# The residual of the output projection: one engine's two passes split over three engines

### What is the reference?

```python
def _layernorm(x, g, b):
    xf = x.astype(jnp.float32)
    mu = jnp.mean(xf, axis=-1, keepdims=True)
    var = jnp.mean(jnp.square(xf - mu), axis=-1, keepdims=True)
    return ((xf - mu) * lax.rsqrt(var + LN_EPS) * g.astype(jnp.float32) + b.astype(jnp.float32)).astype(x.dtype)

xp = _layernorm(jnp.concatenate([meta, x_prompt], axis=1), ln0_g, ln0_b)
...
    mix = jnp.concatenate([o_a, y_b], axis=-1) @ w_o
    h = _layernorm(ALPHA * x + mix, ln1_g, ln1_b)
    ff = (jax.nn.silu(h @ w_gate) * (h @ w_up)) @ w_down
    out = _layernorm(ALPHA * h + ff, ln2_g, ln2_b)
```

### What was edited?

ScalarE now normalises each residual tile in place (scale and bias per row; `mvs` keeps ALPHA times the negative mean times the reciprocal deviation instead of the negative mean). VectorE multiplies the tile by the weight row, in one pass of an ordinary two-input instruction. GpSimd adds the bias row, in two parts per tile, `(t, 0)` being the first 512 columns (1024 for tile 8) and `(t, 1)` the rest: all first parts of tiles 0 to 6 and 8, then their second parts, then both parts of tile 7. The last loads of `w_o` and the first of the feed-forward weights, which GpSimd issues too, stand between and behind these additions. The additions of the second column block wait for the second part.

```diff
+RES_PARTS = [(t, 0) for t in RES_ORDER[:8]] + [(t, 1) for t in RES_ORDER[:8]] + [(7, 0), (7, 1)]
+
+
+def res_cols(t, part):
+
+    mid = 1024 if t == 8 else 512
+    return (mid, 2048) if part else (0, mid)
...
-                    act(mvs[:R, t - 9, 1:2], sm_[q][:R, 3:4], AF.Copy).then_inc(ln_mo.sem)
+                    act(mvs[:R, t - 9, 1:2], sm_[q][:R, 1:2], AF.Copy, scale=ALPHA).then_inc(ln_mo.sem)
...
+            for t in RES_ORDER:
+                R = OWN_TILES[t][1]
+                e.wait_ge(ld_r[t], 16)
+                act(resid[t][:R], resid[t][:R], AF.Identity, scale=mvs[:R, t, 0:1], bias=mvs[:R, t, 1:2]).then_inc(r_n.sem)
...
                 if n == 0:
-                    e.wait_ge(r_b.sem, r_b.at[t])
+                    e.wait_ge(r_b.sem, r_b.at[(t, 0)])
+                elif n == (2 if t == 8 else 1):
+                    e.wait_ge(r_b.sem, r_b.at[(t, 1)])
...
             def resid_in(t):
                 R = OWN_TILES[t][1]
-                rs = resid[t][:R]
-                e.wait_ge(ld_r[t], 16)
-                fused(rs, rs, mvs[:R, t, 1:2], lnA[:R], ALU.add, ALU.mult).then_inc(r_g.sem)
-                e.wait_ge(r_g.sem, r_g.at[t])
-                fused(rs, rs, mvs[:R, t, 0:1], lnB[:R], ALU.mult, ALU.add).then_inc(r_b.sem)
+                e.wait_ge(r_n.sem, r_n.at[t])
+                tensor(resid[t][:R], resid[t][:R], lnA[:R], ALU.mult).then_inc(r_g.sem)
...
             e.wait_ge(ld_B, 16)
             scalar(lnB, lnB, ALPHA, ALU.mult).then_inc(ln_sc)
             e.wait_ge(ld_A, 16)
-            e.wait_ge(ln_sc, 1)
...
+            def resid_bias(t, part):
+                R = OWN_TILES[t][1]
+                a0, a1 = res_cols(t, part)
+                e.wait_ge(r_g.sem, r_g.at[t])
+                e.tensor_tensor(out=resid[t][:R, a0:a1], in0=resid[t][:R, a0:a1], in1=lnB[:R, a0:a1], op=ALU.add).then_inc(r_b.sem)
...
-            load_units(U_WO + 3, U_GROWN)
+            load_units(U_WO + 3, U_WO + 6)
+            e.wait_ge(ln_sc, 1)
+            for t, part in RES_PARTS[:13]:
+                resid_bias(t, part)
+            load_units(U_WO + 6, U_WO + 7)
+            for t, part in RES_PARTS[13:]:
+                resid_bias(t, part)
+            load_units(U_WO + 7, U_GROWN)
...
-            e.wait_ge(r_b.sem, r_b.at[7])
+            e.wait_ge(r_b.sem, r_b.at[(7, 1)])
```

More of the change, by code:

```diff
@@ L468, in build_nc @@
         ld_r = [sem("ld_r%d" % i) for i in range(9)]
-        r_g = sig("r_g", RES_ORDER); r_b = sig("r_b", RES_ORDER)
+        r_n = sig("r_n", RES_ORDER); r_g = sig("r_g", RES_ORDER); r_b = sig("r_b", RES_PARTS)
         wo_fm = sig("wo_fm", range(N_WO)); wo_ad = sig("wo_ad", WO_ADDS)
```

### What does the profiler show before the change?

How to read it: one execution, slowest core, us unless ns; L and a number is a source line. 1 busy time by engine, 2 the same in 40 slices (tenths; PEclk the granted TensorE clock), 3 DMA queues, 4 the chain that set the end, 5 groups by cost and what they waited for, 6 DMA issues and landing times.

```text
span 1923.4 us, 28259 instructions; the slowest of 8 cores (1917.2 to 1923.4 us)
## 1 busy us (share of the span) xinstructions
PE 1779.5 (93%) x10913; PEld 1010.0 (53%) x10913; DVE 931.6 (48%) x1384; ACT 401.7 (21%) x746; POOL 230.9 (12%) x172
## 2 busy tenths in 40 slices
PE   4899876999999997977999999999999999999984
PEld 2454543666666653435646464656565655556632
DVE  5993366544444439494053636351515243342169
ACT  1443453333333310035100000000000000000022
POOL 1000110111111110012600000000000000000025
PEclk9999988999999999988999999999999999999988
DMA  7731964788888789535468686866546456465423
GB/s 157 182 133 17 83 57 42 65 75 76 74 77 74 60 206 188 88 29 60 69 97 126 118 141 122 140 113 87 67 65 88 55 77 79 57 85 61 71 66 142
DMA packets 286123, 176.58 MB, mean 92 GB/s; under 512 B 142875, under 2 KB 275155, under 8 KB 280981
## 3 DMA queue, kind: packets, MB, share of 16 engines
q0 software_dynamic: 245504, 115.35, 53.1%
q1 hardware_dynamic: 40193, 59.01, 10.2%
q10 hardware_dynamic: 296, 0.41, 0.1%
HBM read 272.14 MB, written 17.97 MB: 151 GB/s over the span
## 4 chain that ended last, share of the span: by engine, by line
PE 82%; DVE 8%; issue 5%; ACT 2%; DMA 1%; DVEq 0%; ACTq 0%; POOLq 0%; SPq 0%
PE ps L719 18%; PE ps L801 17%; PE ps L804 17%; PE ps L841 15%; PE ps L535 6%; DVE arC L1178 3%; PE ps L760 2%; PE ps L702 2%; DVE arC L1170 2%; DVE arC L1213 1%; PE ps L653 1%; ACT arC L854 1%; DVE stn L1458 1%; PE ps L520 1%; DMA misc<-ln_b 1%
## 5 line engine op out<-in xcount | busy, mean ns | idle before, releaser
L719 PE MATMUL ps<-arB,slots 128*128 128x363 bf16 (+1 forms) x2304 | 377.7, 320 | 4.4 <-ACT arC L854 4.4
L1170 DVE TENSOR_TENSOR arA<-misc,ps 128x363 bf16<-128x363 f32 x132 | 70.4, 533 | 543.4 <-ACT misc L854 543.4
L719 PEld LDWEIGHTS ps<-arB,slots 128*128 128x128 bf16 x2304 | 222.9, 99 | 134.8 <-issue 15.8
L1170 DVE TENSOR_TENSOR arC<-arC,ps 128x512 f32<-128x512 f32 x320 | 217.9, 685 | 90.8 <-PE ps L841 65.4
L854 ACT ACTIVATE misc<-ps 128x363 f32<-128x363 f32 (+4 forms) x151 | 73.0, 483 | 866.6 <-PE ps L804 859.3
L841 PE MATMUL ps<-slots,arA 128*128 128x512 bf16 (+1 forms) x1008 | 232.8, 381 | 1.8 <-DVE arC L1170 0.8
L801 PE MATMUL ps<-arB,slots 128*128 128x363 bf16 (+1 forms) x1296 | 219.5, 324 | 10.0 <-ACT arB L854 10.0
L804 PE MATMUL ps<-arB,slots 128*128 128x363 bf16 (+1 forms) x1200 | 197.9, 318 | 0.0
L801 PEld LDWEIGHTS ps<-arB,slots 128*128 128x128 bf16 x1296 | 127.3, 99 | 88.5 <-issue 17.7
L841 PE MATMUL ps<-arA 128*128 128x512 bf16 (+1 forms) x576 | 143.3, 380 | 16.7 <-DMA slots<-w_down 10.0
L841 PEld LDWEIGHTS ps<-slots,arA 128*128 128x128 bf16 (+1 forms) x1008 | 92.2, 99 | 119.0 <-issue 17.5
(11 more groups left out here) (177 smaller groups left out, 1680.6 us busy)
## 6 DMA issues: line engine op xcount, KB each, us to landing
slots<-w_in POOLq DMA_DIRECT2D x55, 512.0 KB, 10.0
arC<-xo SPq DMA_DIRECT2D x16, 1024.0 KB, 8.5
slots<-w_down POOLq DMA_DIRECT2D x14, 1024.0 KB, 11.6
slots<-w_gate POOLq DMA_DIRECT2D x13, 1024.0 KB, 17.8
slots<-w_up POOLq DMA_DIRECT2D x12, 1024.0 KB, 13.0
arA<-w_up POOLq DMA_DIRECT2D x9, 1024.0 KB, 13.9
arC<-xp SPq DMA_DIRECT2D x8, 1024.0 KB, 8.1
arA<-w_gate POOLq DMA_DIRECT2D x8, 1024.0 KB, 19.0
```

Source lines behind the costliest of these rows:

```text
L719: ins = e.matmul(ps[:, gi, 0:c1 - c0], lhsT=wv[:, k, :], rhs=xnT[:, k, c0:c1], start=(k == 0), stop=(k == KC - 1))
L1170: return e.tensor_tensor(out=out, in0=in0, in1=in1, op=op)
```

### How long did it take before?

| | before |
|---|---|
| median time, us | 1925.69 |
| profiled execution, us | 1925.03 |
| its span on the slowest core, us | 1923.4 |
| granted TensorE clock, all 8 cores | 0.970 to 0.975 |
| TensorE busy | 1779.5 us (93%) |
| VectorE busy | 931.6 us (48%) |
| ScalarE busy | 401.7 us (21%) |
| GpSimd busy | 230.9 us (12%) |
| output projection on TensorE | 709 to 818 us of the span |

### What was expected?

VectorE was taken to pace TensorE in the output projection until tile 7's addition; ending at 775.8 us, it releases the sixteenth unit 2 us earlier, less half to one us for the restart: gain 1 us, 1924.6 us, range 1919.5 to 1931.

### Did it help?

The edit hardly moved the run time (+0.3%).

The changed kernel takes 1931.47 us against 1926.0 us before (medians; for the same kernel before the change the first three runs had given 1925.69). The ratio is 1.003, with a 95% interval of 1.0017 to 1.0043: slower by a small amount that is clear of the noise, and above the predicted range (1919.5 to 1931). Some executions of a kernel fall into a slower state of the chip: the medians are over all executions, the ratios over the others alone.

What follows compares the result with a forecast made beforehand.

Steps and rivals of the forecast that it cites:

- Where the limit lies: Output projection: VectorE paces TensorE until tile 7's product is added at 777.8 us; everything behind follows the sixteenth unit.
- The work moved: Residual tiles: VectorE loses 9 x 2.35 = 21 us; per tile, ScalarE gains about 2.0 us, GpSimd 4.53 us.
- The first quarters (1.15 us) keep up: GpSimd's first parts of the residual tiles, 1.15 us each, keep pace with multiplications ending at 725.6, 727.9, .
- About 775: GpSimd, after its half tile at 746.9 and parts of 3.4 us, reaches this time with tile 7's 1.15 us piece.
- The ninth unit at about 737 without its wait: TensorE in the output projection: the ninth unit starts at about 737 us, without its 6.2 us wait.
- The restart at the low clock: TensorE before the sixteenth unit idles some 14 us instead of 3.0; its low-clock restart lasts half to one us longer.
- The way to the other side: GpSimd's small pieces take a quarter longer; last addition at 783 us, kernel 1932 us; chance of slower 0.02.

### Why was the prediction wrong?

A gain of 1 us was forecast, to 1924.6 us, and the kernel lost 5.5. The main cause: GpSimd's additions and VectorE's multiplications, both with their inputs in SBUF, did not run at the same time but one after the other, and the change put them side by side, where the prediction gave each its own length. GpSimd's first pieces took 3.27 us each instead of 1.15, and the multiplication of tile 7, whose product releases the sixteenth unit of the output projection, took 11.40 us instead of 2.28. That unit started 5.2 us later than before in the mean of the cores. With GpSimd kept as busy by memsets that read nothing, the same multiplication took 2.28 us and the kernel 1926.59 us instead of 1931.47.

The Trainium skill, page "SBUF — State Buffer", section "Who interferes with whom", states this rule: a VectorE instruction with two SBUF inputs contends with a GpSimd instruction that reads SBUF, not with one that only writes it, and the loser blocks for a whole instruction. On which instructions contend, the traces here agree: 11.40 us beside additions, 2.28 beside memsets; and VectorE's additions from PSUM, with one SBUF input, took 0.69 us beside GpSimd's additions. On how long the loser blocks they differ: at tile 7 VectorE was blocked for three GpSimd additions in a row, 9.1 us, and not for one. At GpSimd's first pieces it was one instruction each way.

Point by point:

- **Where the limit lies: right.** The prediction said that VectorE paces TensorE there, that the sixteenth unit of the projection sets the rest, and that what follows is moved with it. In the kernel before, the changed one, and the changed one with memsets in place of the additions, with the first part of tile 7 moved ahead, and with the bias addition back on VectorE, the mean start of that unit was 776.6, 781.9, 776.3, 772.7 and 775.9 us, and the mean span 1920.3, 1927.5, 1921.7, 1917.9 and 1920.2 us.
- **The work moved: right in the engines' own times.** ScalarE's pass took 2.10 us (2.0 reckoned) and was never waited for at tile 7: it was done at 760.9 us, and the multiplication was issued at 768.8. The multiplication alone takes 2.28 (2.3 reckoned), and 1536 columns on GpSimd 3.41 where they ran undisturbed (3.4 reckoned).
- **"The first quarters (1.15 us) keep up": wrong, and the first failed step.** These are GpSimd's additions to the first 512 columns of each tile, beside VectorE's multiplications, and the sum had no term for one engine blocking the other. They took 3.27 us each, since each had to wait for the multiplication of the next tile, which in turn waited for the one before it. GpSimd's half of tile 8 ended at 751.1 us, where 746.9 had been predicted. With seven unblocked pieces each would have ended before the next product was there, as the 1.6 us memset pieces did, whose half of tile 8 was done at 746.9.
- **"About 775" for GpSimd's first part of tile 7: wrong by two terms.** GpSimd had finished the parts ahead of tile 7 at 778.0 instead of 773.9: 4.1 us, handed down from the first quarters. Then it had to wait until 780.3 for a multiplication that had been issued 11.5 us before: 2.3 us more. The sum, 6.4 us, is nearly the whole distance between the predicted start of the sixteenth unit (776) and the measured one (782.5). Of the 9.1 us for which the multiplication was blocked, only 2.3 lay on the path in this order, because GpSimd would not have come to tile 7 before 778.0 anyway. With tile 7's first part moved ahead of three second parts, both terms stayed (GpSimd still waited 2.31 us), but the 9.1 us of those three additions no longer lay on the path, and the unit started at 773.65.
- **The ninth unit at about 737 without its wait: the start right, the rest without effect on the end.** It started at 737.1, but waited 1.4 us and then 4.3 us for two pieces of its weights. Before the change TensorE came to the second of these only at 746.3 us and did not wait. The fifteenth unit was still done 13 us before the sixteenth could start.
- **The restart at the low clock: right in kind, short in size.** TensorE idled 14.6 us in the mean of the cores (some 14 reckoned). Half to one us was put on the restart, and the stretch from the sixteenth unit to the statistics behind the projection took 41.9 us instead of 40.3 in the mean of the cores, 1.6 more. In the kernel with memsets, TensorE waited 8.5 us there on the slowest core and the stretch took 41.7: this is most of why its spans are 1.4 us above those of before, although its sixteenth unit starts 0.3 us earlier.
- **The way to the other side** was named, GpSimd's small pieces beside VectorE's passes, with 1932 us, and the measured time is close to that, but by luck. It was sized as a slowing of GpSimd's work by a quarter. Instead seven small pieces took 2.8 times as long, the parts of 1536 columns were not slowed at all (3.41 us), and VectorE was blocked too.

### What carries over to other kernels?

Two engines that shut each other out do the work of one. Before work is moved from VectorE to GpSimd, look at which VectorE instructions will run beside it: those with one input in PSUM were not disturbed here, those with two inputs in SBUF were shut out for whole instructions, and both sides lengthened. If the pair must work side by side, let GpSimd come to the tile that the critical path needs before its leftovers, so that its leftovers don't lie on the path; one entry moved in a list was worth 10.3 us here and made the change a gain of 0.23% over the kernel before. And a wait that is taken away may uncover another: behind 6.2 us of waiting for VectorE lay 5.7 us of waiting for weights, which here cost nothing in the end.

### What did the runs show of the hardware?

**Back-to-back GpSimd instructions kept VectorE out for all of them.** On all eight cores the profile has the multiplication of tile 7 begin 0.15 to 0.18 us ahead of the first of three GpSimd additions, and yet it ended some 2.2 us after the third, 11.4 us after its start. Between 725.89 and 748.75 the additions of 512 columns also stood without a gap, and yet there the two took turns, one instruction each: the product for each addition was made only while the addition before it was under way, and was ready 1.1 us before that one ended. From kernel after, the timelines at the end of that stretch:

```profile
745.43 3.32 POOL L1666 TENSOR_TENSOR arC<-arC,misc 128x512 f32<-128x512 f32 x1
747.54 2.00 DVE L1184 TENSOR_TENSOR arC<-arC,ps 128x512 f32<-128x512 f32 x3
748.71 2.36 POOL L1666 TENSOR_TENSOR rsamp<-rsamp,misc 64x1024 f32<-64x1024 f32 x1
751.01 3.45 POOL L1666 TENSOR_TENSOR arC<-arC,misc 128x1536 f32<-128x1536 f32 x1
```

The 512 columns that begin at 745.43 take 3.32 us because VectorE's multiplication of tile 8 (744.86, 2.75 us) holds them up; the 1536 columns at 751.01, with only additions from PSUM on VectorE, take 3.45. Why the earlier start didn't win at tile 7, and why no turn came there, isn't settled by these runs. The start itself is uncertain: the profile has the multiplication begin at 768.76, 0.09 us before VectorE's instruction ahead of it ends (768.16 and 0.69 us), and that leaves 0.06 us to GpSimd's start at 768.91.

**A blocked instruction shows as a busy one.** Neither the waits nor the idle times name this: what shows it is one form of instruction with two lengths, 2.28 and 11.40 us on VectorE, 1.26 and 3.27 us for 512 columns on GpSimd.

**A long wait costs TensorE more than its length.** The granted clock in windows of 6 us around the start of the sixteenth unit; kernel before:

```profile
core 1: us, PE busy (x) PEld busy (x) DVE busy (x) ACT busy (x) POOL busy (x), PEclk, DMA share, GB/s
...
776.00:782.00 6.00, 4.05 (x12) 1.48 (x13) 3.50 (x5) 0.00 (x0) 0.00 (x0) 0.72 0.98 292
782.00:788.00 6.00, 6.00 (x29) 2.76 (x28) 2.48 (x4) 0.00 (x0) 0.63 (x1) 1.00 0.21 38
```

Kernel after:

```profile
770.00:776.00 6.00, 0.00 (x0) 0.00 (x0) 6.00 (x1) 0.00 (x0) 6.00 (x3) 0.74 0.93 102
776.00:782.00 6.00, 0.00 (x0) 0.00 (x0) 4.49 (x2) 0.00 (x0) 3.70 (x3) 0.50 0.45 73
782.00:788.00 6.00, 5.50 (x17) 2.13 (x18) 2.15 (x4) 0.00 (x0) 2.95 (x1) 0.62 0.66 210
```

After the 13 us wait the clock stands at 0.50 of full speed, the lower of its two levels, and the window in which the unit restarts has 0.62, with 17 matmuls (the first 0.5 us of it is still the wait) where a full window has 29. Before, after a wait of 3.00 us, the window of the restart has 0.72 and the next one 1.00.
